# The two ends of eight experts: where a chunk is transposed, and a last result by column halves

## The chip, the cores and the metric

The kernel runs on one core of a Trainium2 chip. The metric is the device time of one execution in microseconds (us), lower is better. Five engines of the core work in parallel and wait for each other by semaphores: TensorE (PE in the profile, PEld for its weight loads), VectorE (DVE), ScalarE (ACT), GpSimd (POOL) and SyncE (SP), whose queue issues the loads of weights.

## What is computed

Two blocks of a transformer on 256 tokens of width 1024, in float32. The change touches one stage of the first block, the mixture of experts: each token goes to two of eight experts, each a gated feed-forward network with 2048 hidden columns.

```python
def swiglu(h, w_gate, w_up, w_down):
    return (jax.nn.silu(h @ w_gate) * (h @ w_up)) @ w_down

def moe_swiglu(h, router, w_gate, w_up, w_down):
...
    vals, idx = lax.top_k(probs, TOP_K)
    wts = vals / jnp.sum(vals, axis=-1, keepdims=True)
    gates = jnp.einsum('tk,tke->te', wts, jax.nn.one_hot(idx, N_EXPERTS, dtype=jnp.float32)).astype(h.dtype)
    out = jnp.zeros_like(ht)
    for e in range(N_EXPERTS):
        out = out + gates[:, e:e + 1] * swiglu(ht, w_gate[e], w_up[e], w_down[e])
```

After it comes the next feed-forward stage (the first of the second block), which begins by norming and transposing x.

## The kernel before

**Slabs.** All weights come as slabs of 128x2048 float32 (1 MB) in one order. SyncE loads slab after slab into six buffers `raw`. ScalarE copies each, rounded, to `whi`, VectorE writes the rest, raw minus whi, to `wlo`, both in three buffers; this pair of copies is the split. `ahead` (two functions of that name, one per engine) splits the slab that is two ahead of the one in work. VectorE's split releases the raw buffer to the next load and the slab to TensorE (`slab_split`); `slab_used` says that TensorE is through with a slab. Every product of float32 accuracy is three products of rounded parts (`three`, L1899 and on): hi by hi, hi by lo, lo by hi.

**The experts' stage** (`routed`, in all three engines). The tokens of an expert are gathered into one tile of 128. The hidden columns are worked in C = 8 chunks of 256. A chunk has three slabs: up_a and up_b (gate and up columns of a chunk, `gu`, 12 products of 512 columns each) and down (12 products into two banks of `acc`, 1024 columns). The position k counts slabs within an expert. The order is up_a 0, up_b 0, up_a 1, up_b 1, down 0, up_a 2, up_b 2, down 1 and so on; the first two slabs of the next expert stand before the last down slab of an expert, so that only the first expert has k 0 and 1, and only the last one ends with two down slabs, at k 22 (3C - 2, down 6) and k 23 (3C - 1, down 7).

**Between up and down.** When up_b of chunk c is through, ScalarE writes its silu to `silu_g`, VectorE multiplies it by the up half into `h_tok` (and adds to gu_read). TensorE turns h_tok by two transposes into `tp` (`transposes`), ScalarE copies them to `hT_hi`, VectorE the rest to `hT_lo` (tp_read), and the down slab of that chunk multiplies these. Normally the transposes of chunk c + 1 stand behind down slab c, one slab after their up_b and two before their own down slab. Two places differ. In the first expert the transposes of chunk 0 stand right behind up_b 0 (k 1). In the last expert the transposes of chunk 7 stand behind down 6 (k 22) and right ahead of down 7 (k 23).

**The result of an expert.** ScalarE copies the 1024 result columns to yg_hi (`result`), VectorE the rest to yg_lo (`result_lo`); in the trace both are named big_r. TensorE spreads them back to the 256 tokens by products with a 0/1 matrix (`rows_back`), and VectorE adds them to x, times the gates. For seven experts this happens within the next expert. For the last one it stands at the end: eight products into four banks, two column halves of two token tiles each, and four additions of 128x512 (`add_half`).

The order on each engine is the order of the code. ScalarE's `ahead` and VectorE's `ahead` are called at the start of each k. The stage is one side of a branch at run time (`one_tile_or_all`), the other side serves crowded experts; each engine jumps over the other side at its end. Behind the branch, TensorE transposes x (L1931), ScalarE and VectorE write actA_hi (L660) and actA_lo (L1163), and the next stage's up products start.

Of the kernel before, what the change touches and what calls it, by code (L numbers as in the profile page):

```python
# [12 lines left out]

# [12 lines left out]
P = 128  # L26
# [32 lines left out]
def program(nc, a, out):  # L59
    ctx = ExitStack()  # L60
    with ctx:
# [287 lines left out]
        yg_hi_done = sem("yg_hi_done")  # L349
# [100 lines left out]
        hT, hT_last = (hT_hi[:, :], hT_lo[:, :]), [v[:, 6:8, :].rearrange("p k n -> p (k n)") for v in A]  # L450

# [181 lines left out]
        def _(act):  # L633
# [84 lines left out]
            def routed(f):  # L718
# [20 lines left out]

                def at(k, ex, first, last, pair):  # L740
                    kind, c = ffn_kind(f, k, ex)
                    ahead(f.s0, k, 0, C // 2 * ex)
# [6 lines left out]
                    t = 0 if k == 1 else c + 1 if kind == "down" and k != 3 * C - 1 else None  # L749
                    if t is not None:  # L750
# [4 lines left out]
                        act.activation(hT_hi[:, 0:2 * P], bank[:, 0:2 * P], ACT.Copy).then_inc(tp_hi, 1)  # L755
# [13 lines left out]
                used(act, f.s0, 3 * C * EXPERTS - 1)  # L769
                result(EXPERTS - 1)  # L770
# [372 lines left out]
        def _(dve):  # L1143
# [13 lines left out]

            def norm_lo(f, bs):
# [340 lines left out]
            def routed(f):  # L1499
# [21 lines left out]

                def add(e, t):
# [5 lines left out]
                def at(k, ex, first, last, pair):  # L1528
                    kind, c = ffn_kind(f, k, ex)
                    ahead(f.s0, k, 0, C // 2 * ex)  # L1530
# [7 lines left out]
                    t = 0 if k == 1 else c + 1 if kind == "down" and k != 3 * C - 1 else None  # L1538
                    if t is not None:
                        dve.wait_ge(tp_hi, f.h0 + t + 1 + C * ex)  # L1540
                        dve.tensor_tensor(hT_lo[:, 0:2 * P], tp[:, (f.u0 + t) % 2, 0:2 * P], hT_hi[:, 0:2 * P].bitcast(F32),
                                          ALU.subtract).then_inc(tp_read, 1)
                    odd, q = pair
# [12 lines left out]
                result_lo(EXPERTS - 1)  # L1556
                for n in range(2):
                    dve.wait_ge(scattered, 2 * EXPERTS - 1 + n)
                    add_half(n, lambda t: acc[:, (2, 0)[n] + t], lambda t: gates[:, t, EXPERTS - 1:])

# [335 lines left out]
        def _(pe):  # L1896
# [510 lines left out]
            def routed(f):  # L2407
# [28 lines left out]
                def at(k, ex, first, last, pair):  # L2436
# [14 lines left out]
                    if kind == "down":  # L2451
# [4 lines left out]
                        for j in range(2):  # L2456
                            cs = slice(j * P, (j + 1) * P)
                            for n in range(2):
                                ns = slice(n * 512, (n + 1) * 512)
                                r = three(acc[:, n], hT_hi[:, cs], hT_lo[:, cs], w[0][:, j, ns], w[1][:, j, ns],  # L2460
                                          c == 0 and j == 0, c == C - 1 and j == 1)
# [307 lines left out]
```

## Time and profile before

| | us |
|---|---|
| median of 3 runs | 2160.53 |
| their spread | 2159.04 to 2161.24 |
| the profiled execution | 2165.21 |
| its span, first to last instruction | 2163.5 |
| TensorE busy in it | 2106.7 (97%) |
| VectorE, ScalarE busy | 1422.5 (66%), 1183.7 (55%) |
| the experts, about | 434 to 1020 of the span |

The page gives busy times of each engine; a matmul is listed from its start to a modelled end, and matmuls overlap, so the distance between two starts is what one costs, and a hole is the idle time in brackets. PEclk is the granted clock of TensorE as a share of 2.4 GHz. Times in rows count from the start of the span.

### The profile page before, as it was taken

The page shows a single profiled execution, that of the slowest core. Times are in us where ns is not written, and L with a number is a line of the kernel's source. Part 1 is how long each engine was busy: PE and PEld are TensorE (multiplying, and loading weights), DVE is VectorE, ACT ScalarE, POOL GpSimd, SP SyncE. Part 2 cuts the span into 40 slices and gives each one's busy share as a digit, 9 for nine tenths or more (in the row PEclk, how much of TensorE's full clock was granted, in tenths as well). Part 3 has the DMA queues.
Part 4 walks back from the last instruction along what each step waited for, and adds up shares of the span by engine and source line. Part 5 has one row for each costly group of instructions (what it writes and reads, how often), then busy time and mean ns, then how long its engine had stood idle before and what let it go on. Part 6 is the DMA issues. An engine that isn't in the chain of part 4 may idle for free.

```text
span 2163.5 us, 28129 instructions
## 1 busy us (share of the span) xinstructions
PE 2106.7 (97%) x10448; PEld 1763.6 (82%) x10448; DVE 1422.5 (66%) x1483; ACT 1183.7 (55%) x1362; POOL 56.2 (3%) x102
## 2 busy tenths in 40 slices
PE   9999999899999999998999999999999999989999
PEld 8888887678878878877888777888788899878887
DVE  5654556479898988998454675545544588575444
ACT  4454456476877777776444565444444466554443
POOL 1000001000000000000100010000000000000000
PEclk9999999999999999999999999999999999989999
DMA  7555443179898898998455443555454445214551
GB/s 286 185 182 187 167 159 117 70 275 359 345 346 336 342 366 322 356 351 330 160 189 188 159 159 141 189 184 185 174 188 167 163 148 207 104 59 175 191 184 52
DMA packets 64296, 457.09 MB, mean 211 GB/s; under 512 B 7328, under 2 KB 7664, under 8 KB 9552
## 3 DMA queue, kind: packets, MB, share of 16 engines
q1 hardware_dynamic: 63616, 455.24, 57.1%
q0 software_dynamic: 448, 0.46, 0.2%
q8 instruction: 57, 0.93, 0.2%
q14 instruction: 31, 0.25, 0.0%
q10 hardware_dynamic: 144, 0.20, 0.0%
HBM read 454.82 MB, written 1.05 MB: 211 GB/s over the span
## 4 chain that ended last, share of the span: by engine, by line
issue 63%; PE 30%; DVE 3%; ACT 1%; DVEq 1%; POOL 1%; DMA 0%; POOLq 0%; ACTq 0%; SPq 0%
PE gu L1902 4%; PE gu L1904 4%; PE gu L1903 4%; PE acc L1902 3%; PE acc L1904 3%; PE acc L1903 3%; PE acc L1980 2%; PE acc L1982 2%; PE acc L1981 2%; DVE wlo L1151 1%; PE tp L1994 0%; DVEq L1726 0%; ACT whi L640 0%; POOL qk_rstd L610 0%; DMA raw<-in_slabs 0%
## 5 line engine op out<-in xcount | busy, mean ns | idle before, releaser
L1151 DVE TENSOR_TENSOR wlo<-raw,whi 128x2048 fp32r<-128x2048 f32 (+1 forms) x436 | 989.0, 2272 | 425.1 <-ACT whi L640 424.0
L640 ACT ACTIVATE whi<-raw 128x2048 fp32r<-128x2048 f32 (+1 forms) x436 | 827.4, 1898 | 237.1 <-PE acc L1904 190.4
L1902 PE MATMUL gu<-whi,actA_hi 128*128 128x512 f32 (+1 forms) x1456 | 579.2, 398 | 2.9 <-DVE actA_lo L1163 1.8
L1904 PE MATMUL gu<-whi,actA_lo 128*128 128x512 f32 (+1 forms) x1456 | 568.2, 390 | 0.0
L1903 PE MATMUL gu<-wlo,actA_hi 128*128 128x512 f32 (+1 forms) x1456 | 567.1, 390 | 0.0
L1902 PEld LDWEIGHTS gu<-whi,actA_hi 128*128 128x128 f32 x1456 | 274.2, 188 | 59.5 <-issue 3.9
L1904 PEld LDWEIGHTS gu<-whi,actA_lo 128*128 128x128 f32 x1456 | 274.0, 188 | 58.2
L1903 PEld LDWEIGHTS gu<-wlo,actA_hi 128*128 128x128 f32 x1456 | 274.8, 189 | 53.0
L1902 PE MATMUL acc<-whi,hT_hi 128*128 128x512 f32 x656 | 256.4, 391 | 5.0 <-DVE wlo L1151 2.8
L1904 PE MATMUL acc<-whi,hT_lo 128*128 128x512 f32 x656 | 255.7, 390 | 0.0
L1903 PE MATMUL acc<-wlo,hT_hi 128*128 128x512 f32 x656 | 255.4, 389 | 0.0
L1902 PEld LDWEIGHTS acc<-whi,hT_hi 128*128 128x128 f32 x656 | 123.2, 188 | 33.0 <-issue 3.4
L1904 PEld LDWEIGHTS acc<-whi,hT_lo 128*128 128x128 f32 x656 | 123.1, 188 | 25.9
L1903 PEld LDWEIGHTS acc<-wlo,hT_hi 128*128 128x128 f32 x656 | 123.2, 188 | 25.0
L693 ACT ACTIVATE hT_hi<-tp 128x512 fp32r<-128x512 f32 x50 | 29.9, 598 | 200.0 <-PE tp L1994 200.0
L1980 PE MATMUL acc<-actA_hi,whi 128*128 128x256 f32 x448 | 128.4, 287 | 3.1 <-DVE wlo L1151 3.1
L1981 PE MATMUL acc<-actA_lo,whi 128*128 128x256 f32 x448 | 127.4, 284 | 0.0
L1982 PE MATMUL acc<-actA_hi,wlo 128*128 128x256 f32 x448 | 127.4, 284 | 0.0
L1210 DVE TENSOR_TENSOR hT_lo<-tp,hT_hi 128x512 fp32r<-128x512 f32 x50 | 34.6, 692 | 115.3 <-ACT hT_hi L693 115.3
L708 ACT ACTIVATE silu_g<-gu,n_rstd 128x256 f32<-128x256 f32 x55 | 26.1, 475 | 119.3 <-PE gu L1904 119.3
L1902 PE MATMUL acc<-whi,actA_hi 128*128 128x512 f32 (+1 forms) x224 | 89.0, 397 | 1.9 <-DVE actA_lo L1774 1.9
L1980 PEld LDWEIGHTS acc<-actA_hi,whi 128*128 128x128 f32 x448 | 86.6, 193 | 3.5 <-DVE wlo L1151 3.5
(400 smaller groups left out, 2179.0 us busy)
## 6 DMA issues: line engine op xcount, KB each, us to landing
raw<-in_slabs SPq DMA_DIRECT2D x427, 1024.0 KB, 4.8
raw<-in_slabs SPq DMA_DIRECT2D x4, 576.0 KB, 3.7
raw<-in_slabs SPq DMA_DIRECT2D x2, 768.0 KB, 4.1
raw<-in_slabs SPq DMA_DIRECT2D x2, 640.0 KB, 3.8
x<-in_x SPq DMA_DIRECT2D x2, 512.0 KB, 4.3
out<-x SPq DMA_DIRECT2D x2, 512.0 KB, 2.8
vecs<-in_vecs ACTq DMA_DIRECT2D x1, 192.0 KB, 4.1
raw<-in_slabs SPq DMA_DIRECT2D x1, 128.0 KB, 3.0
```

Source lines behind the costliest of these rows:

```text
L640: act.activation(whi[:, n0 % SPLIT, 0:w], raw[:, n0 % RAW, 0:w], ACT.Copy).then_inc(slab_hi, 1)
L693: act.activation(to[0], tp[:, (f.u0 + c) % 2], ACT.Copy).then_inc(tp_hi, 1)
L708: act.activation(silu_g[:, 1, :], gu[:, 1, 0:FC], ACT.Silu, scale=n_rstd[:, f.m - 1, 1:2]).then_inc(gu_silu, 1)
L1151: dve.tensor_tensor(wlo[:, n0 % SPLIT, 0:w], raw[:, n0 % RAW, 0:w], whi[:, n0 % SPLIT, 0:w].bitcast(F32), ALU.subtract).then_inc(slab_spli ...
L1210: dve.tensor_tensor(to[1], tp[:, (f.u0 + c) % 2], to[0].bitcast(F32), ALU.subtract).then_inc(tp_read, 1)
L1902: pe.matmul(o, xh, wh, start=start, stop=False)
L1903: pe.matmul(o, xh, wl, start=False, stop=False)
L1904: return pe.matmul(o, xl, wh, start=False, stop=stop)
L1980: pe.matmul(o, w[0][:, kt, bs], aT_hi[:, kt], start=kt == 0, stop=False)
L1981: pe.matmul(o, w[0][:, kt, bs], aT_lo[:, kt], start=False, stop=False)
L1982: r = pe.matmul(o, w[1][:, kt, bs], aT_hi[:, kt], start=False, stop=kt == KT - 1)
```

## The change

In the first expert the transposes of chunk 0, with ScalarE's and VectorE's copies of them, move from k 1 to k 2, behind the slab up_a 1. In the last expert the transposes of chunk 7 move into the middle of down 6, after its first six products; since the other six still read hT, the new copies go to `hT_spare`, the second halves of the same tiles. VectorE splits slab 23 in two halves of 1024 columns, one on either side of h_tok of chunk 7; its copy of chunk 7 goes ahead of the split of slab 24. Down 7 goes by columns: both row blocks into the first bank, then both into the second, and `y_half` says that the first bank is complete. ScalarE and VectorE copy the result in two halves of 512 columns, and each half's four scatter products wait for that half only. The split of slab 25, which stood at the start of k 23, comes after the result on ScalarE and after the last additions on VectorE.

```diff
@@ ScalarE
+                def last_result(n):
+                    if n:
+                        used(act, f.s0, 3 * C * EXPERTS - 1)
+                    else:
+                        act.wait_ge(y_half, 1)
+                    act.activation(yg_hi[:, 512 * n:512 * n + 512], acc[:, n], ACT.Copy).then_inc(yg_hi_done, 1)
...
+                    if last and k == 3 * C - 1:
+                        last_result(0)
+                        last_result(1)
                     ahead(f.s0, k, 0, C // 2 * ex)
...
-                    t = 0 if k == 1 else c + 1 if kind == "down" and k != 3 * C - 1 else None
+                    t = 0 if first and k == 2 else c + 1 if kind == "down" and k != 3 * C - 1 else None
...
-                        act.activation(hT_hi[:, 0:2 * P], bank[:, 0:2 * P], ACT.Copy).then_inc(tp_hi, 1)
+                        to = hT_spare if last and t == C - 1 else hT
+                        act.activation(to[0][:, 0:2 * P], bank[:, 0:2 * P], ACT.Copy).then_inc(tp_hi, 1)
...
-                used(act, f.s0, 3 * C * EXPERTS - 1)
-                result(EXPERTS - 1)
@@ VectorE
+            def half_ahead(base, k, per, half):
+                n0, hs = base + k + 2, slice(SLAB // 2 * half, SLAB // 2 * (half + 1))
+                if half == 0:
+                    dve.wait_ge(slab_hi, n0 + 1 + RAW * per)
+                r = dve.tensor_tensor(wlo[:, n0 % SPLIT, hs], raw[:, n0 % RAW, hs], whi[:, n0 % SPLIT, hs].bitcast(F32),
+                                      ALU.subtract)
+                if half:
+                    r.then_inc(slab_split, 1)
...
+                def last_result_lo(n):
+                    cs = slice(512 * n, 512 * n + 512)
+                    dve.wait_ge(yg_hi_done, EXPERTS + n)
+                    dve.tensor_tensor(yg_lo[:, cs], acc[:, n], yg_hi[:, cs].bitcast(F32), ALU.subtract).then_inc(yg_lo_done, 1)
...
-                    ahead(f.s0, k, 0, C // 2 * ex)
+                    if last and k == 3 * C - 3:
+                        half_ahead(f.s0, k, C // 2 * ex, 0)
+                    elif not (last and k >= 3 * C - 2):
+                        ahead(f.s0, k, 0, C // 2 * ex)
...
+                    if last and k == 3 * C - 2:
+                        ahead(f.s0, k, 0, C // 2 * ex)
...
-                result_lo(EXPERTS - 1)
+                last_result_lo(0)
+                last_result_lo(1)
                 for n in range(2):
                     dve.wait_ge(scattered, 2 * EXPERTS - 1 + n)
                     add_half(n, lambda t: acc[:, (2, 0)[n] + t], lambda t: gates[:, t, EXPERTS - 1:])
+                ahead(f.s0, 3 * C * EXPERTS - 1)
@@ TensorE
+                        at_end = last and c == C - 1
+                        h_hi, h_lo = hT_spare if at_end else hT
+                        for a, b in itertools.product(range(2), range(2)):
+                            j, n = (b, a) if at_end else (a, b)
...
+                            if at_end and j:
+                                r.then_inc(slab_used if n else y_half, 1)
+                            if last and c == C - 2 and (j, n) == (0, 1):
+                                transposes(C - 1, ex, odd)
...
-                        if k == 1:
+                        if first and k == 2:
                             transposes(0, ex, odd)
...
-                pe.wait_ge(yg_lo_done, EXPERTS)
                 for n in range(2):
+                    pe.wait_ge(yg_lo_done, EXPERTS + n)
```

How the rows stand on an engine, of before and of the changed kernel (each with its own line numbers; a row is line, operation, out<-in, shape, and the count of equal ones in a row).

VectorE at the start of the first expert, before: L1151 is the split of a slab, L1537 h_tok, L1541 hT_lo.

```order
L1151 TENSOR_TENSOR wlo<-raw,whi 128x2048 x2
L1537 TENSOR_TENSOR h_tok<-gu,silu_g 128x256
L1541 TENSOR_TENSOR hT_lo<-tp,hT_hi 128x256
L1151 TENSOR_TENSOR wlo<-raw,whi 128x2048 x2
L1537 TENSOR_TENSOR h_tok<-gu,silu_g 128x256
```

The same place now (L1164 split, L1568 h_tok, L1575 hT_lo).

```order
L1164 TENSOR_TENSOR wlo<-raw,whi 128x2048 x2
L1568 TENSOR_TENSOR h_tok<-gu,silu_g 128x256
L1164 TENSOR_TENSOR wlo<-raw,whi 128x2048
L1575 TENSOR_TENSOR hT_lo<-tp,hT_hi 128x256
L1164 TENSOR_TENSOR wlo<-raw,whi 128x2048
L1568 TENSOR_TENSOR h_tok<-gu,silu_g 128x256
```

The split of slab 4 now stands between h_tok and hT_lo of chunk 0.

TensorE in the last expert, before: the end of down 6, the transposes of chunk 7 (L2429), the start of down 7.

```order
L1902 MATMUL acc<-whi,hT_hi 128x512
L1903 MATMUL acc<-wlo,hT_hi 128x512
L1904 MATMUL acc<-whi,hT_lo 128x512
L2429 MATMUL tp<-ident,h_tok 128x128 x2
L1902 MATMUL acc<-whi,hT_hi 128x512
```

Now, in the middle of down 6: the transposes (L2467) have six of its products ahead of them, and six more and then down 7 behind.

```order
L1940 MATMUL acc<-whi,hT_hi 128x512
L1941 MATMUL acc<-wlo,hT_hi 128x512
L1942 MATMUL acc<-whi,hT_lo 128x512
L2467 MATMUL tp<-ident,h_tok 128x128 x2
L1940 MATMUL acc<-whi,hT_hi 128x512
```

The rows read alike; what moved is the transposes, by six products.

VectorE at the end of the last expert, before, from the split of slab 23 on: L1519 is the result's rest, L1201 the additions to x.

```order
L1151 TENSOR_TENSOR wlo<-raw,whi 128x2048 x2
L1537 TENSOR_TENSOR h_tok<-gu,silu_g 128x256
L1151 TENSOR_TENSOR wlo<-raw,whi 128x2048
L1541 TENSOR_TENSOR hT_lo<-tp,hT_hi 128x256
L1151 TENSOR_TENSOR wlo<-raw,whi 128x2048
L1519 TENSOR_TENSOR big_r<-acc,big_r 128x1024
L1201 SCALAR_TENSOR_TENSOR x<-acc,gates,x 128x512 x4
L471 UNCONDITIONAL_BRANCH
```

Now:

```order
L1164 TENSOR_TENSOR wlo<-raw,whi 128x2048
L1175 TENSOR_TENSOR wlo<-raw,whi 128x1024
L1568 TENSOR_TENSOR h_tok<-gu,silu_g 128x256
L1175 TENSOR_TENSOR wlo<-raw,whi 128x1024
L1575 TENSOR_TENSOR hT_lo<-tp,hT_hi 128x256
L1164 TENSOR_TENSOR wlo<-raw,whi 128x2048
L1548 TENSOR_TENSOR big_r<-acc,big_r 128x512 x2
L1223 SCALAR_TENSOR_TENSOR x<-acc,gates,x 128x512 x4
L1164 TENSOR_TENSOR wlo<-raw,whi 128x2048
L474 UNCONDITIONAL_BRANCH
```

Slab 23's split is in two, h_tok between them; the splits of slabs 24 and 25 have each moved down, the latter to the very end.

## Rows read from the trace of the kernel before

**Rows 1.** The page, busy time of each engine (share of the span) and instructions.

```profile
PE 2106.7 (97%) x10448; PEld 1763.6 (82%) x10448; DVE 1422.5 (66%) x1483; ACT 1183.7 (55%) x1362; POOL 56.2 (3%) x102
```

**Rows 2.** Waits, 434 to 1020: engine line <- releaser: us in total, times, longest.

```profile
SPq L482 <- DVE wlo L1151: 507.9, 192, 34.4
...
ACT whi L640 <- PE gu L1904: 27.9, 48, 2.2
```

**Rows 3.** TensorE over time, first expert: start, us, engine line op, [idle before <-releaser].

```profile
439.50 0.39 PE L1904 MATMUL gu<-whi,actA_lo 128*128 128x512 f32 x1
442.23 0.44 PE L2429 MATMUL tp<-ident,h_tok 128*128 128x128 f32 x2 [2.34 <-DVE h_tok L1537]
...
449.60 0.39 PE L1902 MATMUL acc<-whi,hT_hi 128*128 128x512 f32 x1
```

**Rows 4.** TensorE by stretch: us, busy (instructions), granted clock, DMA share, GB/s.

```profile
442.30:446.60 4.30, 4.30 (x13) 0.60 0.68 248
459.00:480.00 21.00, 21.00 (x97) 1.00 0.95 373
484.00:486.00 2.00, 1.34 (x7) 1.00 0.91 299
...
1020.30:1023.80 3.50, 3.45 (x8) 0.56 0.43 178
1027.20:1030.50 3.30, 3.30 (x9) 0.55 0.00 0
...
1922.10:1927.60 5.50, 5.46 (x13) 0.50 0.21 58
```

**Rows 5.** TensorE over time, end of the last expert and start of the next stage.

```profile
1009.74 0.39 PE L1902 MATMUL acc<-whi,hT_hi 128*128 128x512 f32 x1
...
1012.47 0.38 PE L2429 MATMUL tp<-ident,h_tok 128*128 128x128 f32 x2
1014.99 0.47 PE L1902 MATMUL acc<-whi,hT_hi 128*128 128x512 f32 x1 [2.15 <-DVE hT_lo L1541]
...
1020.35 0.80 PE L2412 MATMUL acc<-big_r 128*128 128x512 f32 x1 [2.37 <-DVE big_r L1519]
...
1024.64 1.06 PE L1931 MATMUL tp<-ident,x 128*128 128x128 f32 x8 [0.81 <-DVE x L1201]
1027.20 0.77 PE L1902 MATMUL gu<-whi,actA_hi 128*128 128x512 f32 x1 [1.50 <-DVE actA_lo L1163]
```

**Rows 6.** VectorE over time, first expert.

```profile
439.21 2.29 DVE L1151 TENSOR_TENSOR wlo<-raw,whi 128x2048 fp32r<-128x2048 f32 x1 [1.63 <-ACT whi L640]
441.75 0.42 DVE L1537 TENSOR_TENSOR h_tok<-gu,silu_g 128x256 f32<-128x256 f32 x1 [0.24 <-ACT silu_g L748]
```

**Rows 7.** ScalarE over time, first expert.

```profile
439.96 1.28 ACT L748 ACT_TABLE_LOAD   x1 [0.79 <-PE gu L1904]
```

**Rows 8.** ScalarE over time, last expert.

```profile
1010.00 0.39 ACT L748 ACTIVATE silu_g<-gu 128x256 f32<-128x256 f32 x1 [0.80 <-PE gu L1904]
1010.28 1.91 ACT L640 ACTIVATE whi<-raw 128x2048 fp32r<-128x2048 f32 x1
```

**Rows 9.** VectorE over time, end of the last expert and start of the next stage.

```profile
1009.23 2.29 DVE L1151 TENSOR_TENSOR wlo<-raw,whi 128x2048 fp32r<-128x2048 f32 x1 [0.25 <-ACT whi L640]
...
1019.07 1.23 DVE L1519 TENSOR_TENSOR big_r<-acc,big_r 128x1024 fp32r<-128x1024 f32 x1 [1.68 <-ACT big_r L738]
1022.46 2.81 DVE L1201 SCALAR_TENSOR_TENSOR x<-acc,gates,x 128x512 f32<-128x512 f32 x4 [2.17 <-PE acc L2413]
1026.18 1.66 DVE L1163 SCALAR_TENSOR_TENSOR actA_lo<-tp,vecs,actA_hi 128x256 fp32r<-128x256 f32 x4 [0.90 <-ACT actA_hi L660]
```

**Rows 10.** The page, costliest groups: busy, mean ns of one | idle before.

```profile
L693 ACT ACTIVATE hT_hi<-tp 128x512 fp32r<-128x512 f32 x50 | 29.9, 598 | 200.0 <-PE tp L1994 200.0
...
L1210 DVE TENSOR_TENSOR hT_lo<-tp,hT_hi 128x512 fp32r<-128x512 f32 x50 | 34.6, 692 | 115.3 <-ACT hT_hi L693 115.3
```

**Rows 11.** TensorE over time, first slab after the ssd stage.

```profile
1922.14 0.77 PE L1902 MATMUL acc<-whi,actA_hi 128*128 128x512 f32 x1 [1.93 <-DVE actA_lo L1774]
```

More of the change, by code:

```diff
@@ L14 @@
+import itertools
 import numpy as np
@@ L348, in program @@
             "picked", "gathered", "xg_hi_done", "xg_lo_done", "yg_lo_done", "scattered")]
-        yg_hi_done = sem("yg_hi_done")
+        yg_hi_done, y_half = sem("yg_hi_done"), sem("y_half")
         odd_hi_done, odd_lo_done = sem("odd_hi_done"), sem("odd_lo_done")
@@ L450, in program @@
         hT, hT_last = (hT_hi[:, :], hT_lo[:, :]), [v[:, 6:8, :].rearrange("p k n -> p (k n)") for v in A]
+        hT_spare = [v[:, 2 * P:4 * P] for v in (hT_hi, hT_lo)]
         def each_expert(e, fn):
@@ L1537, in at @@
                         dve.tensor_tensor(h_tok[:, 0, :], gu[:, c % 2, FC:2 * FC], silu_g[:, 0, :], ALU.mult).then_inc(gu_read, 2)
-                    t = 0 if k == 1 else c + 1 if kind == "down" and k != 3 * C - 1 else None
+                    if last and k == 3 * C - 3:
+                        half_ahead(f.s0, k, C // 2 * ex, 1)
+                    t = 0 if first and k == 2 else c + 1 if kind == "down" and k != 3 * C - 1 else None
                     if t is not None:
                         dve.wait_ge(tp_hi, f.h0 + t + 1 + C * ex)
-                        dve.tensor_tensor(hT_lo[:, 0:2 * P], tp[:, (f.u0 + t) % 2, 0:2 * P], hT_hi[:, 0:2 * P].bitcast(F32),
+                        hi, lo = hT_spare if last and t == C - 1 else hT
+                        dve.tensor_tensor(lo[:, 0:2 * P], tp[:, (f.u0 + t) % 2, 0:2 * P], hi[:, 0:2 * P].bitcast(F32),
                                           ALU.subtract).then_inc(tp_read, 1)
+                    if last and k == 3 * C - 2:
+                        ahead(f.s0, k, 0, C // 2 * ex)
                     odd, q = pair
@@ L2455, in at @@
                         w = [z[:, sl].rearrange("p (j n) -> p j n", j=2) for z in (whi, wlo)]
[L2456 to L2461, printed above, removed]
-                        r.then_inc(slab_used, 1)
-                        if k != 3 * C - 1:
+                        at_end = last and c == C - 1
+                        h_hi, h_lo = hT_spare if at_end else hT
+                        for a, b in itertools.product(range(2), range(2)):
+                            j, n = (b, a) if at_end else (a, b)
+                            cs, ns = slice(j * P, (j + 1) * P), slice(n * 512, (n + 1) * 512)
+                            r = three(acc[:, n], h_hi[:, cs], h_lo[:, cs], w[0][:, j, ns], w[1][:, j, ns],
+                                      c == 0 and j == 0, c == C - 1 and j == 1)
+                            if at_end and j:
+                                r.then_inc(slab_used if n else y_half, 1)
+                            if last and c == C - 2 and (j, n) == (0, 1):
+                                transposes(C - 1, ex, odd)
+                        if not at_end:
+                            r.then_inc(slab_used, 1)
+                        if k != 3 * C - 1 and not (last and c == C - 2):
                             transposes(c + 1, ex, odd)
```

## The prediction

> **What bounds the kernel now.** I read the busy times first: TensorE is at work 97% of the span, so time can only come out of its holes and out of stretches at its lower clock [rows 1]. Then I read who waits for whom over the experts, 434 to 1020 us. The queue that loads the weight slabs waits 192 times for VectorE's split, 507.9 us in all, and no row of that view has ScalarE waiting for a load; TensorE is not kept waiting by memory [rows 2]. Third, TensorE in order of time at the two ends of the experts.
>
> At the first expert TensorE issues its last product of slab 1 at 439.50, then stands 2.34 us until VectorE has written h_tok, turns it at 442.23, and goes on. Slab 4, the first down slab, starts at 449.60 [rows 3]. The products between are not all at full speed: 442.3 to 446.6 has a granted clock of 0.60, so most of it is at 1.2 GHz [rows 4]. At full clock the 12 products of a slab go out in 1012.47 - 1009.74 = 2.73 us, 0.227 each [rows 5]; at the lower clock one takes 5.50 / 13 = 0.42, as from 1922.1 to 1927.6 [rows 4]. So the hole costs more than its 2.34 us: 449.60 - 439.50 = 10.10 us for 25 products and two transposes, where 24 x 0.227 + 0.4 would be about 6.
>
> At the last expert the holes are 2.15 (for hT_lo), 2.37 (for big_r, the split result), 0.81 (for x) and 1.50 us (for actA_lo of the next stage), and the eight scatter products and the first eight of the next stage run at clocks of 0.56 and 0.55 [rows 4, 5].
>
> **Part 1, the first chunk's transposes one slab later.** TensorE now goes from slab 1 straight into slab 2, whose split was complete long before; the split at 439.21 to 441.50 is that of slab 3 [rows 6]. Slab 2 goes out from 439.73 to 442.45. h_tok is ready at 441.75 + 0.42 = 442.17 [rows 6], so the transposes at 442.45 wait for nothing: the table load of 1.28 us from 439.96 [rows 7] and the silu, which ends at 441.65, are hidden by slab 2, with 0.3 us to spare, and without that cover the wait of 2.34 us would be back.
>
> What is late next is slab 4. It needs VectorE's split of slab 4 and hT_lo of chunk 0, which had two slabs of cover and now have one. ScalarE: whi of slab 4 now follows the silu, 441.6 to 443.5; hT_hi (transposes written at 442.9) 443.5 to 443.85. VectorE: wlo of slab 4 from 443.54 for 2.29 us to 445.8, then hT_lo, as long as h_tok, 0.42 us to 446.2 [rows 6]. PE is through slab 3 (442.61 + 2.73) at 445.35 and starts slab 4 at 446.2 + 0.1 = 446.3, after a hole of about 0.75 us. A hole of nearly this size, the 0.66 us that TensorE is not busy between 484 and 486, left the clock at 1.00 [rows 4], so I count no slow products behind it. Gain: 449.60 - 446.3 = **3.3 us**. Next is h_tok of chunk 1: silu 445.65 to 446.05, wlo of slab 5 to 448.4, h_tok to 448.8, against a slab 4 that goes out until 449.1. No hole. The loads move earlier with the splits that release them.
>
> **Part 2, the last chunk turned amid slab 22.** (Slabs of the last expert are 22, the last but one down, and 23.) The silu ends at 1010.39 [rows 8]. VectorE takes the first half of the split of slab 23 from 1009.23; half of the whole one's 2.29 is 1.15, the 128x1024 subtraction of big_r took 1.23 [rows 9]: done at 1010.4. Then h_tok, 0.42, to 1010.9, and the other half to 1012.0. TensorE has the first six products of slab 22 out at 1009.74 + 6 x 0.227 = 1011.1, so the transposes wait for nothing, by 0.2 us only. ScalarE is at whi until 1010.28 + 1.91 = 1012.2, then hT_hi, 128x256 like the silu, 0.39 to 1012.5; VectorE hT_lo to 1012.95; slab 23 starts at 1013.1 instead of 1014.99 [rows 5, 8, 9]: **1.9 us**, of 2.15.
>
> **Part 3, the result by halves.** Slab 23's first half is complete at 1014.7, and ScalarE's copy of 128x512 (0.60 us, from the rows of such copies) and VectorE's subtraction (0.69) run beside the second half, which ends at 1016.05 [rows 10]; they are done at 1016.1, when the first scatter can start. So of the 2.37 us hole 0.1 is left before the first half, and the second half's copy and subtraction (0.60 + 0.69, to 1017.5) are hidden but for 0.2 us behind four scatter products, 0.9 us at full clock. With the holes gone I take full clock here, as beside the hole of 484 to 486 [rows 4]. The scatter ends at 1018.7. VectorE adds from 1017.45, two per half at (2.81 / 4 =) 0.70: first half 1018.9, second 1020.3 [rows 9].
>
> **Part 4, what the change puts in the way.** The split of slab 25 (ahead at k 23) is moved behind the result on ScalarE and behind the adds on VectorE. On ScalarE it runs 1016.7 to 1018.6, before the next stage's transposes are there: free. On VectorE it stands at 1020.25 to 1022.5, and behind it wait norm_lo of the next stage and, for that, TensorE. The transposes of x come 0.81 us after the last scatter product before, although the first half of x had been added by 1022.46 + 1.4 = 1023.9, 0.74 earlier [rows 5, 9]; I keep this 0.8, which is then at the branch out of the one-tile path: 1019.55. ScalarE's copies would let norm_lo start 1.54 after that, 1021.1 (1026.18 - 1024.64) [rows 5, 9]. The split holds it until 1022.5: 1.4 us given back. VectorE's own branch, so far hidden in its wait for ScalarE, comes after the split; no row shows it alone, the nearest bound is TensorE's 0.8, the other is nothing. I take 0.4, between them, because VectorE skips fewer instructions. norm_lo then starts at 1022.9, and the next stage's first product 1.02 after it (1027.20 - 1026.18) at 1023.9, instead of 1027.20: **3.3 us** for parts 2 to 4 together, 2.9 to 3.7 by that bound. The Trainium skill ("Runtime: NRT & Kernel Launch", Instruction fetch mechanics) says that a taken branch whose target lies outside the instructions already held must fetch them first. The trace agrees at TensorE's 0.8; by that rule VectorE's would be paid in full, and parts 2 to 4 would be worth 2.9. The load queue gets slab 25's release about 2 us later than before by the clock of the trace; it has waited for nothing else all along [rows 2], and the loads it has out are five.
>
> **Sum.** 3.3 + 3.3 = 6.6 us. The profiled execution took 2165.21 us, of which the span is 2163.5; it would take 2158.6. It lies 4.7 above the median of the runs, 2160.53; the edit takes the same out of that: **2153.9 us**.
>
> **The rivals.**
> - *The slow products stay at the start.* If the 0.75 us hole, or work that is no hole at all, lets the clock fall as at 442.3 to 446.6, some eight products cost 0.2 us more each: 1.6 of the 3.3 is lost, 2155.5. For it: the stretch of 0.60 [rows 4]. Against: the hole of 0.66 without one.
> - *The clock at the next stage.* Before slab 24's first product TensorE now idles some 3.3 us around eight transposes, where it idled 1.50. After the hole of 1.93 us until 1922.14 all 13 instructions up to 1927.6 ran at 0.50 [rows 4, 11]; 12 slow products where there are 8 now cost 0.8 us more: 2154.7. If the low clock instead falls within the idle time, up to 1.5 comes back: 2152.4. The Trainium skill ("TensorE: Matmul & The Clock Gate", Part 1: The HAM clock gate) has the clock fall to 1.2 GHz in idle time and return under work; by it the first of the two is the likelier, which the stretch at 1922 shows too.
> - *The loads take the start's gain.* Over 459 to 480 the DMA engines are busy 0.95 at 373 GB/s [rows 4]. Were they the limit, the experts would end when they end now and 3.3 remain: 2157.2. Against: ScalarE never waits for a load.
> - *The transposes come too early.* If h_tok is late at slab 22 (0.2 us spare) TensorE stops there; with the whole split ahead of it, it was ready at 1011.86, so at most 0.75 us: 2154.7.
> - *Slower.* One mechanism: after the long idle before the next stage TensorE stays at 1.2 GHz well into that stage. Each product at 0.42 for 0.227 loses 0.2 us; 33 of them beyond today's eight eat up the 6.6, some 55 make the kernel slower by over 0.2%, about 2165. Against: the longest stretch that I found, at 1922, is 12 products.
>
> **How the numbers follow.** The forecast, with its rest at the clock and branch bounds, 0.70; slow products at the start 0.10; longer slow stretch at the next stage alone 0.07; loads 0.05; early transposes 0.05; slower 0.03. A gain under 4.3 us (0.2%, about what a measurement of this kernel can tell from no change) is that of the loads, and of two of the others together, with part 4 at its dear end: 0.17 for no difference, 0.80 faster, 0.03 slower. The range: the gain at its least, 1.7 + 2.9 - 0.8 = 3.8 with a microsecond of scatter (the runs span 2159.04 to 2161.24), to its most, 3.4 + 3.7 + 1.5 = 8.6: 2151.7 to 2157.6.
>
> **What would show it.** Start: no hole at the silu's table load, one of 0.5 to 1 us before the first down slab, released by hT_lo or wlo; clock 1.00 over the ten us. End: a hole of 0.3 us before slab 23; the first scatter product within 0.3 us of slab 23's end; at full clock; then one hole of about 3 us before the next stage, released by actA_lo, with a 2.29 us wlo right ahead of it on VectorE. Wrong would be: a hole of 2 us anywhere in the experts, a wait for a load, or the first product of the next stage less than 5 us earlier than 1027.20.

## The result and the profile after

| | before | changed |
|---|---|---|
| median, 20 runs each | 2162.23 us | 2158.93 us |
| lowest to highest | 2157.25 to 2166.25 | 2154.34 to 2161.58 |
| span of the profiled execution | 2163.5 | 2157.4 |

The ratio is 0.9982, 95% interval 0.9976 to 0.9989: 3.9 us faster, between 2.4 and 5.2. The forecast was 6.6. Two things put the 2158.93 us outside the range of 2151.7 to 2157.6: the gain is smaller, and the runs of before in this comparison lie 1.7 us above the three that the forecast started from. (The measured ratio taken off those three, 2160.53 us, would give 2156.6, inside the range; the gain misses its 6.6 all the same.) The two spans differ by 6.1 us, but 1.3 of it is there before the experts begin (their first product is at 434.15 before and 432.81 now), where nothing was changed. I therefore count from marks within the stage.

The page after, its first row [rows 1]:

```profile
PE 2104.2 (98%) x10448; PEld 1760.6 (82%) x10448; DVE 1422.4 (66%) x1485; ACT 1183.8 (55%) x1363; POOL 56.2 (3%) x102
```

**The start.** TensorE over time in the changed kernel [rows 3]:

```profile
432.81 0.50 PE L1940 MATMUL gu<-whi,actA_hi 128*128 128x512 f32 x1 [0.31 <-DVE actA_lo L1528]
...
441.15 0.38 PE L2467 MATMUL tp<-ident,h_tok 128*128 128x128 f32 x2
444.96 0.47 PE L1940 MATMUL acc<-whi,hT_hi 128*128 128x512 f32 x1 [0.69 <-DVE hT_lo L1575]
```

VectorE beside it [rows 6]:

```profile
440.45 0.42 DVE L1568 TENSOR_TENSOR h_tok<-gu,silu_g 128x256 f32<-128x256 f32 x1 [0.25 <-ACT silu_g L762]
442.18 2.29 DVE L1164 TENSOR_TENSOR wlo<-raw,whi 128x2048 fp32r<-128x2048 f32 x1 [1.31 <-ACT whi L643]
444.39 0.42 DVE L1575 TENSOR_TENSOR hT_lo<-tp,hT_hi 128x256 fp32r<-128x256 f32 x1
```

The transposes wait for nothing, and the one hole that is left, 0.69 us, is ended by hT_lo, which had to wait for slab 4's split ahead of it. The first down slab starts 444.96 - 432.81 = 12.15 us after the first product, instead of 449.60 - 434.15 = 15.45.

**The end.** TensorE over time [rows 5]:

```profile
1005.20 0.39 PE L1940 MATMUL acc<-whi,hT_hi 128*128 128x512 f32 x1
...
1006.56 0.38 PE L2467 MATMUL tp<-ident,h_tok 128*128 128x128 f32 x2
...
1008.52 0.47 PE L1940 MATMUL acc<-whi,hT_hi 128*128 128x512 f32 x1 [0.19 <-DVE hT_lo L1575]
...
1011.56 0.50 PE L2450 MATMUL acc<-big_r 128*128 128x512 f32 x1
...
1012.92 0.50 PE L2450 MATMUL acc<-big_r 128*128 128x512 f32 x1 [0.16 <-DVE big_r L1548]
...
1013.72 0.40 PE L2451 MATMUL acc<-big_r 128*128 128x512 f32 x1
...
1017.73 1.94 PE L1969 MATMUL tp<-ident,x 128*128 128x128 f32 x8 [3.62 <-issue]
1020.75 0.76 PE L1940 MATMUL gu<-whi,actA_hi 128*128 128x512 f32 x1 [1.08 <-DVE actA_lo L1185]
```

The holes of 2.15 and 2.37 us are gone. A new one of 3.62 us stands in front of the transposes of x, and its releaser is "issue": no semaphore that the trace knows ended it. VectorE over time [rows 9]:

```profile
1004.69 1.23 DVE L1175 TENSOR_TENSOR wlo<-raw,whi 128x1024 fp32r<-128x1024 f32 x1 [0.25 <-ACT whi L643]
...
1012.80 2.77 DVE L1223 SCALAR_TENSOR_TENSOR x<-acc,gates,x 128x512 f32<-128x512 f32 x4
1015.48 2.28 DVE L1164 TENSOR_TENSOR wlo<-raw,whi 128x2048 fp32r<-128x2048 f32 x1
1019.73 1.73 DVE L1185 SCALAR_TENSOR_TENSOR actA_lo<-tp,vecs,actA_hi 128x256 fp32r<-128x256 f32 x4 [1.96 <-ACT actA_hi L663]
```

x was complete for the first transposes at 1012.80 + 1.39 = 1014.2, 3.5 us before they started. The split of slab 25, which ends at 1017.76, is not what TensorE waited for behind them either: VectorE stood idle for 1.96 us after it. TensorE by stretch [rows 4]:

```profile
440.00:446.00 6.00, 5.31 (x25) 1.00 0.61 217
...
1011.50:1014.10 2.60, 2.38 (x9) 1.00 0.89 340
1014.10:1017.70 3.60, 0.02 (x1) 0.96 0.22 89
1017.70:1020.70 3.00, 1.94 (x8) 0.50 0.52 153
1020.70:1024.30 3.60, 3.55 (x9) 0.51 0.40 168
```

The first expert and the scatter keep full clock now. After the long hole the eight transposes (1.94 us, before 1.06) and the next eight products run at 1.2 GHz, a granted clock of 0.50 and 0.51.

### The profile page after: what moved, and what is told of

Read it like the earlier page. It is cut to its first block, busy times and chain, and to the rows that moved or that the text cites. A ratio compares the mean times of both kernels' runs of the same rounds, so it can differ in the third digit from the quotient of the medians.

```text
span 2157.4 us, 28132 instructions
## 1 busy us (share of the span) xinstructions
PE 2104.2 (98%) x10448; PEld 1760.6 (82%) x10448; DVE 1422.4 (66%) x1485; ACT 1183.8 (55%) x1363; POOL 56.2 (3%) x102
## 4 chain that ended last, share of the span: by engine, by line
issue 63%; PE 30%; DVE 3%; ACT 1%; POOL 1%; DVEq 1%; DMA 0%; POOLq 0%; ACTq 0%; SPq 0%
PE gu L1940 4%; PE gu L1942 4%; PE gu L1941 4%; PE acc L1940 3%; PE acc L1941 3%; PE acc L1942 3%; PE acc L2018 2%; PE acc L2020 2%; PE acc L2019 2%; DVE wlo L1164 1%; PE tp L2032 0%; ACT whi L643 0%; DVEq L1764 0%; POOL qk_rstd L613 0%; DMA raw<-in_slabs 0%
## 5 line engine op out<-in xcount | busy, mean ns | idle before, releaser
L1164 DVE TENSOR_TENSOR wlo<-raw,whi 128x2048 fp32r<-128x2048 f32 (+1 forms) x435 | 986.7, 2272 | 421.0 <-ACT whi L643 419.9
```

The source lines that it names most:

```text
L1164: dve.tensor_tensor(wlo[:, n0 % SPLIT, 0:w], raw[:, n0 % RAW, 0:w], whi[:, n0 % SPLIT, 0:w].bitcast(F32), ALU.subtract).then_inc(slab_spli ...
```

## The experiments

All marks in one table, from the rows of each kernel's TensorE over time. "Down" is the first down slab of the first expert, from the stage's first product; the others count from the start of slab 22: the first scatter product, the transposes of x, the next stage's first product, and its second group of transposes, which stands behind any slow products. The ratio is to before, each with its own runs of before on the same chip.

```
                       down   scatter  transp.  next   second  ratio  interval
before                 15.45   10.61    14.90  17.46   21.67
changed                12.15    6.36    12.53  15.55   20.02   0.9982 0.9976-0.9989
e1 first expert only   12.15   12.20    16.28  18.84   21.65   0.9980 0.9970-0.9990
e2 last expert only    15.47    6.33    12.56  15.12   20.38   0.9997 0.9988-1.0006
e3 near jump           12.11    6.38     9.18  13.53   18.78   0.9968 0.9956-0.9980
e4 sides swapped       11.98    6.37     9.16  13.50   16.35   0.9980 0.9971-0.9989
e5 split later         12.11    6.37    12.30  15.32   20.58   0.9981 0.9972-0.9990
e6 swap, idle, split   12.09    6.34     9.15  11.71   14.54   0.9961 0.9948-0.9975
e7 before, near jump   15.45   10.63    14.29  16.85   19.68   0.9993 0.9983-1.0003
e8 transposes only     15.28    8.76    16.10  19.12   23.68   1.0011 1.0001-1.0021
e9 loads held          12.15    6.36    11.31  14.33   18.63   0.9984 0.9975-0.9994
e10 e8, loads held     15.28    8.76    12.81  15.37   18.20   0.9999 0.9990-1.0008
e11 split, held        12.10    6.36    11.43  14.45   18.67   0.9968 0.9957-0.9979
```

**The two parts apart.** The first expert's part alone: the `diff` lines with `first and k == 2` on three engines, and nothing else.

> The kernel before with the first chunk's transposes one slab later, and nothing of the last expert's end changed. My account: from the first product of slab 0 to the first product of slab 4 12.15 us instead of 15.45, the hole behind slab 1 gone, one of 0.7 us ahead of slab 4, and no product at the lower clock in the first expert; 3.2 us faster than before in the trace (0.15%). Rival, the loads or VectorE's backlog take it back later in the experts: slab 23 of the last expert would start less than 2 us earlier, counted from the first product of slab 0. The holes at the end stay at 2.15, 2.37, 0.8 and 1.5 us.

The first slab 4 comes at 12.15, and slab 22 of the last expert 572.30 us after the stage's first product where it was 575.59: 3.3 us, kept through all eight experts. The ratio of 0.9980 is 4.3 us (2.2 to 6.5). The rival of the loads is out. (Here the scatter starts late, at 12.20: slab 23 had eight products at the lower clock, from 1012.48 to 1015.90, and six of the scatter's were slow as well. The next stage's first products then ran at full clock, which they did not before, so that the second transposes stand where they stood, 21.65 for 21.67.)

The last expert's part alone, the changed kernel with `k == 1` put back:

> The changed kernel with the first chunk's transposes back behind slab 1: the last expert's end alone. My account after the first result: slab 23 1.9 us earlier, the first scatter product 2.3 more, and then a hole of 3.6 us on TensorE ahead of the transposes of x that no semaphore ends, so that the next stage's first product is only about 1.9 us earlier than before, counted from the start of slab 22; 1.7 us faster than before (0.08%), the first expert's hole of 2.3 us back. If the gains of the two parts did not add, this and the run of the first part alone would sum to clearly more or less than 0.18%.

```profile
1022.46 1.07 PE L1969 MATMUL tp<-ident,x 128*128 128x128 f32 x8 [3.67 <-issue]
```

The marks are near those of the changed kernel: the first product at 15.12, behind the same hole; the second transposes are 1.3 us earlier than before. (The transposes of x took 1.07 us here, as long as at full clock, where those of the changed kernel took 1.94 behind a hole of the same length; the slow products came only after them.) 0.9997 with its interval holds both 0 and the expected 1.7 us. So of the change's gain the start brings 3.2 to 3.3 us and the end, by the second transposes, 1.3 (this run) to 1.65 (the changed kernel).

**What the hole is.** The changed kernel, with the crowded side left out on three engines:

```diff
             with e.If(n <= P):
                 one_tile()
             with e.Else():
-                all_tokens()
+                e.drain()
```

> The changed kernel with the crowded side of the branch left out on TensorE, VectorE and ScalarE (one drain stands there; these inputs never take it), so that the jump at the experts' end lands a few instructions on instead of behind some 1,200 on TensorE. Theory 1, the hole of 3.62 us is the fetch of instructions behind the far jump: it falls to under 0.8 us, and the transposes of x follow the first half of x; the split of slab 25 on VectorE is then what the next stage waits for, and its first product comes 1.5 to 2.5 us earlier. Theory 2, the hole is a wait that the trace does not name (for VectorE's split of slab 25, which ended at 1017.76 as the transposes started at 1017.73): the hole stays at 3.6 us. Theory 3, any taken jump costs this, near or far: the hole stays too.

TensorE of that kernel:

```profile
1015.92 1.06 PE L1969 MATMUL tp<-ident,x 128*128 128x128 f32 x8 [0.23 <-DVE x L1223]
...
1020.27 0.77 PE L1940 MATMUL gu<-whi,actA_hi 128*128 128x512 f32 x1 [3.28 <-DVE actA_lo L1185]
```

VectorE of that kernel:

```profile
1017.05 2.28 DVE L1164 TENSOR_TENSOR wlo<-raw,whi 128x2048 fp32r<-128x2048 f32 x1
1019.25 1.65 DVE L1185 SCALAR_TENSOR_TENSOR actA_lo<-tp,vecs,actA_hi 128x256 fp32r<-128x256 f32 x4
```

The hole is 0.23 us and ended by x. Neither a wait for VectorE (the split still ends after the transposes' start) nor a price of every jump is left: it is the far jump. (The edit shortens the jump on all three engines, but the hole that goes is one on TensorE that no semaphore ended.) And now what the prediction's part 4 described is there, actA_lo right behind the split with no idle time between, and TensorE waiting 3.28 us for it. It was real, but covered by the longer hole. The first product comes 2.0 us earlier than in the changed kernel, as expected, the second transposes 1.2. The kernel is 6.9 us faster than before by the ratio; its interval still touches that of the changed kernel.

The same with before:

> The kernel before with the crowded side of the branch left out on TensorE, VectorE and ScalarE, as in the run with the near jump. If the far jump costs about 4 us from the last release of TensorE on and was all but covered by the eight scatter products, little is there to gain: the hole of 0.81 us before the transposes of x falls to 0.1 to 0.3, and the kernel is 0.5 to 0.7 us faster (0.03%, not to be told by the times). If a far jump cost something at other places too, or the 0.3% of the near run came from elsewhere in the program, this run would be faster by 1.5 us or more in the trace.

0.6 us at the transposes, 14.29 for 14.90, and at the first product, 16.85 for 17.46, as expected. Before the change the far jump was all but hidden by the eight scatter products. But the second transposes come 2.0 us earlier (19.68 for 21.67), more than the expectation allowed: the next stage's first products ran at full clock here, granted 1.00 from 1025.5 to 1028.3, where before eight of them were slow. So a jump that showed as 0.6 us may have cost up to 2.0 with what the clock did behind it; one trace does not tell, and the ratio, 0.9993, does not tell either from nothing.

**The split of slab 25 alone.** VectorE writes the next stage's first actA_lo ahead of it:

```diff
-                    one_tile_or_all(dve, lambda: routed(f), lambda: ffn(f))
+                    def one_tile():
+                        routed(f)
+                        norm_lo(after_f, (0, 1))
+                        ahead(f.s0, 3 * f.C * EXPERTS - 1)
+
+                    def all_tokens():
+                        ffn(f)
+                        norm_lo(after_f, (0, 1))
...
```

> The changed kernel, but VectorE writes the next stage's first four actA_lo before the split of slab 25 instead of behind it (both sides of the branch write them, so no order is left to the code behind it). Theory 1 (the far jump sets TensorE's hole): with the jump in place the split was never in the way; the hole of 3.6 us and the next stage's first product, 15.5 us after the start of slab 22, stay within 0.3 us, and the time is the changed kernel's within 0.1%. Theory of the prediction (the split costs 1.4 us): the first product comes 1 to 1.5 us earlier.

TensorE of it, the hole still there:

```profile
1018.51 1.94 PE L1980 MATMUL tp<-ident,x 128*128 128x128 f32 x8 [3.35 <-issue]
1021.53 0.76 PE L1951 MATMUL gu<-whi,actA_hi 128*128 128x512 f32 x1 [1.08 <-DVE actA_lo L1185]
```

15.32 for 15.55, ratio 0.9981: with the far jump in place the split costs 0.2 us or nothing, not 1.4.

**The sides in the other order**, so that the jump stands at the experts' start:

```diff
-            with e.If(n <= P):
-                one_tile()
-            with e.Else():
+            with e.If(n > P):
                 all_tokens()
+            with e.Else():
+                one_tile()
```

> The changed kernel with the two sides of the branch in the other order: the crowded side stands first and is jumped over at the experts' start, the one-tile side runs straight into the next stage. Theory 1 (fetch behind a far jump): the hole of 3.6 us at the end goes down to under 0.5, the jump's 3.5 to 4.5 us now stand at the start on TensorE, where its gather, idle products and the wait for actA_lo hide most of it, leaving 0.5 to 1.5 us; in all 0.5 to 2 us faster than the changed kernel. Theory 2 (an unnamed wait for VectorE's split): the hole stays, no gain. The next stage's first product waits for VectorE's split of slab 25 in theory 1.

```profile
433.61 3.02 PE L1947 MATMUL gu<-zero_r 128*128 128x512 f32 x12 [2.21 <-issue]
```

The end is that of the near jump (13.50), but the hole, 2.21 us, went to the start, and behind it TensorE still worked off its 12 idle products before its first real one, at 436.46. Counted from the stage ahead (its first product behind the idle ones, at 427.40 here and 425.76 in the changed kernel) that is 9.06 us instead of 7.05, so 2.0 us are lost at the start and 2.05 gained at the next stage's first product. The second transposes would leave 1.7 us of gain; the ratio, 0.9980, shows none over the changed kernel. My 0.5 to 1.5 us for the start was too low, because I had counted those idle products as cover although they stand behind the jump.

**All three.** The swap, the idle products ahead of the branch, the split behind actA_lo:

```diff
                 gather(0, 1, 0)
+                idle_products(gu[:, 0], 12)
...
-                idle_products(gu[:, 0], 12)
                 each_expert(pe, at)
```

> The changed kernel with three edits: the one-tile side of the branch stands second and runs straight into the next stage; TensorE's 12 idle products ahead of the first expert stand before the branch instead of behind it, so that they cover the jump there; and VectorE's split of slab 25 goes behind the next stage's first actA_lo. If the jump and behind it the split are the two things in the way, TensorE's transposes of x come 9.2 us after the start of slab 22 instead of 12.5, the next stage's first product 11.7 to 12.0 instead of 15.5, and the first expert starts no later than before: 3.5 us faster than the changed kernel, 8 us (0.37%) faster than before. If idle products before the jump do not cover it, the first product of the experts comes 1 to 2 us later and that much is lost. If only the jump mattered, it would be no faster than the run with a near jump, 0.32%.

```profile
434.37 0.47 PE L1951 MATMUL gu<-whi,actA_hi 128*128 128x512 f32 x1 [0.85 <-DVE actA_lo L1528]
...
1015.67 1.06 PE L1980 MATMUL tp<-ident,x 128*128 128x128 f32 x8 [0.25 <-DVE x L1223]
1018.23 0.47 PE L1951 MATMUL gu<-whi,actA_hi 128*128 128x512 f32 x1 [1.49 <-DVE actA_lo L1185]
```

TensorE's first product waits for actA_lo again, not for the jump, though by the count above it still comes 0.5 us later than in the changed kernel (434.37 - 426.78 = 7.59 instead of 7.05); the next stage starts at 11.71 and at full clock. The ratio of 0.9961 (0.9948 to 0.9975) is 8.4 us, the fastest kernel of this study, and it beats the changed one; only its five runs make the interval wide.

**Why the same jump cost 0.8 us before and 3.6 now.** One part of the end alone, the transposes of chunk 7 amid slab 22, with slab 23 and its result as before:

> The kernel before with one part of the change: the transposes of chunk 7 amid the last but one down slab, with the spare tiles and slab 23's split in two halves; the last down slab, the result and the scatter as before. Slab 23 starts 3.3 us after slab 22 instead of 5.25 and everything behind it, the scatter, the jump and the next stage, comes 1.9 us earlier, since the four holes behind it keep their lengths: the first product of the next stage 15.5 us after slab 22 instead of 17.46, the same as with the halves. Then the halves gained 2.3 us on the scatter and lost all of it to the jump. If instead the halves hold part of the gain, this run has the next stage at 16 or later.

This missed. Slab 23 and the scatter are 1.9 us earlier, but the next stage's first product is 1.7 us later and the kernel slower than before by 0.11% (0.01 to 0.21), since the transposes of x stand behind a hole of 3.93 us, after the same eight scatter products that hid the jump before:

```profile
1025.79 1.94 PE L1966 MATMUL tp<-ident,x 128*128 128x128 f32 x8 [3.93 <-issue]
```

So neither the distance of the jump nor the number of products ahead of it decides. The view of the DMA queues by single microseconds (packets, MB, share of 16 engines) shows what does. The changed kernel, 1014 to 1015 and then 1015 to 1016:

```profile
q1 hardware_dynamic: 47, 0.32, 75.8%
...
q8 instruction: 1, 0.02, 6.7%
...
q1 hardware_dynamic: 8, 0.00, 0.5%
```

Before, 1022 to 1023, with 46 packets of q1 in the microsecond ahead of it:

```profile
q8 instruction: 1, 0.02, 6.8%
q1 hardware_dynamic: 4, 0.00, 0.2%
```

q1 carries the slabs. One packet of instructions lands as the slab loads run out, and the transposes come 2.5 to 2.6 us after it: at 1024.64 for a packet just behind 1022.0, at 1017.73 for one at 1015.1, and with the transposes alone at 1025.79 for one at 1023.3.

That these packets are TensorE's instructions no view says, but three things fit. In the two kernels with the near jump (e3, e7) the last one lands at 1003 and 1005, and none at the jump. With the sides swapped (e4) one lands at 430.9, and the hole at the experts' start ends 2.7 us later. And the loop over the middle six experts is three passes over the same code: in the kernel before q8 brings six packets from 506 to 638, five of them within the first pass (about 513 to 659), then none until one at 954, when the loop is over. The two jumps back to the loop's start, at about 659 and 805, go over two experts' worth of products, and TensorE has no hole there. So, if these packets are TensorE's, a jump is not dear for its length but where its target has to be fetched.

To test the part of the loads I held back the two loads that the splits of slabs 23 and 24 release:

```diff
...
+                    if behind and k in (5, 6):
+                        sp.wait_ge(tp_full, norm_f.u0 + 1)
                     load(f.s0 + k + 6 * i + 3 * f.C * ex, (f.s0 + k) % RAW, SLAB)
```

> The changed kernel with one wait added on the load queue: the loads of the slabs five and six behind the experts' last one but one (29 and 30, released by the splits of slabs 23 and 24) wait until TensorE has written the first transposes of x. What is still open is why the far jump costs TensorE 0.8 us of hole before the change and 3.6 to 3.9 with it, at one and the same distance. Theory 1: the fetch of the instructions behind the jump stands behind the slab loads in the same 16 DMA engines; in every trace so far the 16 KB packet of the instruction queue lands within a microsecond of the last packet of the loads, and the transposes follow 2 to 2.5 us later. With the two loads held the engines are idle at the jump, the packet lands about a microsecond after the last scatter product was issued, and the hole falls from 3.6 to 1.5 to 2.3 us; the next stage's first product 13.5 us after slab 22 instead of 15.5 (VectorE's split of slab 25 then sets it), 2 us less. Theory 2: the fetch has a fixed price from the last release on: the hole stays at 3.6 us.

```profile
1019.57 1.94 PE L1974 MATMUL tp<-ident,x 128*128 128x128 f32 x8 [2.40 <-DVE x L1228]
```

The hole is 2.40 us instead of 3.62, just above the expected range. (The row names x as its end, but the first half of x was added well over 2 us earlier, so the jump is still what lasts.) No load is in flight from 1013 on, the instruction packet lands at 1017.1, 0.3 us after the last scatter product was issued, and the transposes again follow 2.5 us later. The next stage's first product is at 14.33: 1.2 us gained, not the 2 expected, since the transposes came late and ran at the lower clock (1.94 us). The ratio, 0.9984, does not tell it from the changed kernel.

> The kernel before with the transposes of chunk 7 amid slab 22 (the slower one), and the same two loads held (the split of slab 25 comes early here, so its load, of slab 31, is held with them as it stands behind them in the queue). Theory 1 (the fetch waits for the loads): the hole of 3.93 us before the transposes of x falls under 1.2 us, the next stage's first product from 19.1 to 15 to 15.7 us after slab 22, and the kernel goes from 0.1% slower than before to 0.07 to 0.1% faster. Theory 2 (fixed price): hole and time stay.

```profile
1023.76 1.06 PE L1971 MATMUL tp<-ident,x 128*128 128x128 f32 x8 [0.57 <-issue]
1026.32 0.47 PE L1942 MATMUL gu<-whi,actA_hi 128*128 128x512 f32 x1 [1.50 <-DVE actA_lo L1189]
```

The clearest of them in the trace: 3.93 us become 0.57, the first product goes from 19.12 to 15.37, by an edit that touches only the time of some loads. The ratio went from 1.0011 to 0.9999; the two intervals overlap, so the times alone do not show it, and the second one holds the expected 0.999 too.

The packets' landing, from the view of the queues by tenths of a microsecond, sets all nine kernels with the far jump at the end side by side. "Release" is the start of the first scatter product behind TensorE's last wait:

```
                    release  packet  after    transposes  after   slab load
                                     release              packet  then in flight
before              1020.35  1022.0   1.7     1024.64     2.6     yes
changed             1012.92  1015.1   2.2     1017.73     2.6     yes
e2 last only        1017.59  1019.8   2.2     1022.46     2.7     yes
e5 split later      1013.96  1016.0   2.0     1018.51     2.5     yes
e8 transposes only  1018.45  1023.3   4.9     1025.79     2.5     yes
e1 first only       1018.64  1019.7   1.1     1022.72     3.0     no
e9 loads held       1015.98  1017.1   1.1     1019.57     2.5     no
e10 e8, held        1019.71  1020.8   1.1     1023.76     3.0     no
e11 split, held     1012.49  1013.6   1.1     1016.20     2.6     no
```

With no load in flight the packet lands 1.1 us after the release, four times of four; with loads in flight 1.7 to 4.9 us after it, and then each time some 0.3 us behind the last large packets of q1. So from the release to the first instruction behind the far jump it took 3.6 to 4.1 us when the engines were free, and 4.3 to 7.3 us when they were not.

> The changed kernel with VectorE's split of slab 25 behind the next stage's first actA_lo, and with the two loads held: a version that keeps the order of the branch's sides. Theory 1: the transposes of x as in the run with the loads held, 10.3 to 11 us after slab 22, and nothing of VectorE's in between, so the first product 2.6 us behind them, at 12.9 to 13.6, 2 to 2.6 us less than the changed kernel; 0.28 to 0.33% faster than before in all. Theory 2: as the changed kernel.

Transposes at 11.43 and the first product at 14.45, not 12.9 to 13.6: the transposes came later than the 10.3 to 11 expected, and took 1.94 us at the lower clock, which cost the rest. The ratio is 0.9968 (0.9957 to 0.9979); by the marks (the changed kernel's 0.9982 less 1.1 us) it would be 0.9977, which lies within the interval, so I take the 1.1 us of the trace and not the 3 of the median.

## Why the prediction missed

- **Part 1, right.** 3.3 us forecast, 3.3 measured, with the hole of 0.75 us (0.69), its releaser hT_lo, full clock, and 3.2 of the gain left at slab 22 of the last expert.
- **Part 2, right.** Slab 23 1.9 us earlier; the first half of a split took 1.23 us, the upper of the two rows that bounded it, which left 0.2 us spare as forecast. That alone it would be worth nothing, even a loss (e8), was not foreseen.
- **Part 3, right up to the scatter.** Slab 22 to scatter was forecast as 1016.1 - 1009.74 = 6.4 us and is 6.36; the second half's wait 0.16 us instead of 0.2; full clock.
- **Part 4 is the step that failed**, in the sentence "I keep this 0.8, which is then at the branch out of the one-tile path: 1019.55". The 0.81 us was what stuck out of the jump, not what it costs; this wait was mis-sized. Before, TensorE's first scatter product was released at 1020.35 and the transposes came 4.29 us later; eight scatter products, the seven slow ones among them, filled most of that. With the scatter split into two releases and at full clock only 1.2 us of work stand behind the second one, and the transposes came 4.8 us after it, behind a hole of 3.62 us instead of 0.8. From slab 22 that puts them at 12.53 where 9.8 was forecast, 2.7 late. They and the copy behind them then took 0.46 us more at the lower clock, and the 1.4 of the split and the 0.4 of VectorE's branch were not paid: 2.7 + 0.46 - 1.8 = 1.4 us, which is 15.55 for the forecast 14.2 to the next stage's first product. That two misses partly cancel is luck. The sentence of the Trainium skill on taken branches beside it ("Runtime: NRT & Kernel Launch", Instruction fetch mechanics) was the right mechanism: the near jump, whose target is a few instructions on, has no such hole (0.23 us). I added a price by it on VectorE and took TensorE's for the 0.8 us that showed.
- **The split of slab 25**: forecast to give back 1.4 us, and nothing to see of it in the changed kernel (e5). It is real once the jump is out of the way (e3, 3.28 us of hole). VectorE's own branch, counted at 0.4 us with a bound of 0.8, was hidden in the changed kernel; in e9 VectorE's idle time behind that split is 0.74 us and ended by ScalarE, so there it cost no more than that.
- **Clock.** The rival of the longer idle time came true in part: the transposes took 1.94 for 1.06 us, and eight products were slow, as many as before. Of the 1.9 us that the next stage's first product gained, the second transposes still show 1.65.
- **Sum by the trace**: 3.2 + 1.65 = 4.85 us instead of 6.6; by the runs 3.9, 2.4 to 5.2. The load rival and the slow-products-at-the-start rival did not happen.
- **The range** is not quite its own sum: gains of 3.8 to 8.6 us and a microsecond of scatter give 2150.9 to 2157.7, not 2151.7 to 2157.6. The measured 2158.93 lies outside both.

What stays open: the time from the packet to the first instruction behind the jump is 2.5 to 2.7 us in seven kernels and 3.0 in two (e1, e10), and what happens in it no view shows. That the packet waits in the engines behind slab packets, rather than being asked for later, is inferred from e9, e10 and e11, where holding the loads brought it forward; no view shows when a packet was asked for. Packets of q8 also land in the midst of loads where the code runs straight on, as at 1015 in e4, so that it is not shown that one always waits until the loads run out. Why the clock fell before the transposes in some kernels and behind them in others is open too.

## What to carry to other kernels

A hole of 0.8 us in front of an instruction tells what is left uncovered, not what the thing costs: before taking products away ahead of a jump, measure from the last release to the first instruction behind it, and check what else uses the DMA engines then. Where two paths of a branch are long, let the likely one run straight on and put work that waits for nothing in front of the branch; here that, with one split of VectorE's moved out of the way, gave 4.5 us on top of the change (0.9961 for 0.9982). Swapping the sides alone gave nothing that the times show (0.9980).

## What was not expected of the hardware

- After a jump over some 1,200 instructions TensorE's next work came 4.3 to 7.3 us after its last release with weight loads in flight and 3.6 to 4.1 us with none (holes of 0.6 to 3.9 us, by what stood in front); with a target a few instructions on the hole was 0.2 us, and the jumps back in the loop over the experts left none.
- Not one packet of q8 landed in the second and third pass of that loop (none in 316 us), after five in the first.
- Holding back loads brought work forward: the transposes of x came 3.3 us earlier in e10 than in e8.
- Making one part of the end earlier made the kernel slower (e8, 1.0011), most likely because the same jump met the loads at another moment: its packet landed 4.9 us after the release instead of 1.7.
